# Moving one weight block between attention heads, and three smaller reorderings, in a two-model fp32 kernel

## What was changed

Four edits. (1) The first block of `w_o`'s first group (chunks 0 to 3) is issued in the head loop before the transposes of head 6, and the phase itself then issues only the second block. (2) In first groups, all blocks but the last one use the order of later groups: all wide products, then the low ones, with the wait for each input chunk kept. (3) In `w_pg3`, VectorE evicts the gate's product before it splits the weight block of `j == 1`, as it did in `w_pg1` and `w_pg2`. (4) ScalarE's queue issues the two output transfers of the second token tile, SyncE's queue those of the first.

```diff
             for h in range(2):
-                for t in range(NT):
-                    sp.wait_ge(scaled_act if t else scaled_dve, h + 1)
-                    sp.dma_start(out[0][t * P:(t + 1) * P, h * D // 2:(h + 1) * D // 2],
-                                 out_tok[:, t, h * D // 2:(h + 1) * D // 2]).then_inc(s_out, 16)
+                sp.wait_ge(scaled_dve, h + 1)
+                sp.dma_start(out[0][0:P, h * D // 2:(h + 1) * D // 2],
+                             out_tok[:, 0, h * D // 2:(h + 1) * D // 2]).then_inc(s_out, 16)
...
-            def product_group(p, g, i, per, first):
+            def product_group(p, g, i, per, first, part=None):
 
                 bank = (p.group0 + g) % 2
-                if p.group0 + g >= 2:
+                if p.group0 + g >= 2 and (part is None or 0 in part):
                     pe.wait_ge(val_done, lin(p.group0 + g - 1, per, i))
...
-                for j, kn in enumerate(p.kns):
+                for j in range(len(p.kns)) if part is None else part:
+                    kn = p.kns[j]
...
-                    if p.halves(g) and not first and j % 2 == 0:
+                    rows = p.halves(g) and not (first and ends)
+
+                    def input_there(kk, c):
+                        if first and c == 0:
+                            pe.wait_ge(ready, p.ready + p.k0[j] + kk + 1)
+
+                    if rows and j % 2 == 0:
                         if F:
                             pe.wait_ge(hi_done, lin(s + 1, RING if i is not None else 0, i))
                         else:
                             pe.wait_ge(lo_done, lin(s + 1, RING if i is not None else 0, i))
                         for kk, c in places:
+                            input_there(kk, c)
                             high(kk, c, False)
...
-                    elif p.halves(g) and not first:
+                    elif rows:
                         pe.wait_ge(lo_done, lin(s + 1, RING if i is not None else 0, i))
                         for kk, c in places:
+                            input_there(kk, c)
                             low(kk, c, False)
...
-                        product_group(p, g, None, 0, g == 0)
+                        product_group(p, g, None, 0, g == 0, part=[1] if p.name == "w_o" and g == 0 else None)
...
+                        if i == MLA_H:
+                            product_group(by["w_o"], 0, None, 0, True, part=[0])
                         if i - 2 < MLA_H:
                             mla_head(i - 2, "pT")
...
                 act_fn(part, part, ACT.Copy, scale=rstd_tok[:, 1:2]).then_inc(scaled_act, 1)
+                act.wait_ge(scaled_act, h + 1)
+                act.dma_start(out[0][P:T, h * D // 2:(h + 1) * D // 2], part).then_inc(s_out, 16)
...
-                            if p.name in ("w_pg1", "w_pg2") and j == 1:
+                            if p.name in ("w_pg1", "w_pg2", "w_pg3") and j == 1:
                                 evacuate(p, g, None, 0)
...
-                        if p.name not in ("w_pg1", "w_pg2"):
+                        if p.name not in ("w_pg1", "w_pg2", "w_pg3"):
                             evacuate(p, g, None, 0)
```

More of the change, by code:

```diff
@@ L636, in product_group @@
                             k = p.k0[j] + kk
-                            if first and c == 0:
-                                pe.wait_ge(ready, p.ready + k + 1)
+                            input_there(kk, c)
                             st, en = k == 0, k == nk - 1
```

## The program it belongs to

```python
for i in range(DEPTH_2):
    h = h + FFN_RES_WEIGHT * swiglu_ffn(rmsnorm_2(h, ffn_norm1[i]), ffn1_w1[i], ffn1_w3[i], ffn1_w2[i])
    m = rmsnorm_2(h, mix_norm[i])
    ...
        h = h + mla(m, positions, mla_w_a[j], mla_q_norm[j], mla_kv_norm[j],
                    mla_w_uq[j], mla_w_ukv[j], mla_w_o[j])
    h = h + FFN_RES_WEIGHT * swiglu_ffn(rmsnorm_2(h, ffn_norm2[i]), ffn2_w1[i], ffn2_w3[i], ffn2_w2[i])
return rmsnorm_2(h, final_norm)

def mla(h, positions, ...):
    ...
        p = jax.nn.softmax(jnp.where(mask[None, None], s, -jnp.inf), axis=-1)
        outs.append(jnp.einsum("bhqk,bkhd->bqhd", p, v[:, :q1]))
    o = jnp.concatenate(outs, axis=1)
    return o.reshape(o.shape[0], seq, N_HEADS * V_HEAD) @ w_o
```

## Baseline

| | |
|---|---|
| median of 3 runs | 1507.54 us (1507.5 to 1509.26) |
| the profiled execution: its time, its span | 1508.31 us, 1506.6 us |
| TensorE busy | 1483.1 us (98%), granted clock 0.999 |
| VectorE, ScalarE busy | 1140.3 us (76%), 748.1 us (50%) |
| chain of waits | TensorE lines 606, 612, 647: 30%, 15%, 12% |
| `w_o`'s first matmul; end of its first group's 16th low product | 1288.81 us; about 1294.4 us |
| last matmul ends; both scalings begin; first output DMA issued | 1499.0 us; 1501.58 us; 1502.10 us |
| four output issues on SyncE's queue together | 1.82 us |
| DMA rate in 1503 to 1504, 1504 to 1505, 1505 to 1506 us | 383, 377, 275 GB/s |

### One profiled run, no edit

The page is one execution under the profiler, slowest core; times in us unless marked ns, Lnnn a source line. Parts: engine busy times, 40 slices in busy tenths (PEclk is TensorE's granted clock), DMA queues, the critical chain, the costliest instruction groups (busy, mean ns, idle before and its releaser), DMA issues.

```text
span 1506.6 us, 25207 instructions
## 1 busy us (share of the span) xinstructions
PE 1483.1 (98%) x9770; PEld 1328.2 (88%) x9770; DVE 1140.3 (76%) x1521; ACT 748.1 (50%) x1011; POOL 39.8 (3%) x77
## 2 busy tenths in 40 slices
PE   8999999999999999999999999999999999999997
PEld 6889899998888988888986988899888998888887
DVE  6877766799865688787876977678776698887754
ACT  5645446444433475554544555345544444555443
POOL 1000000200000000000121000000000000000000
PEclk9999999999999999999999999999999999999999
DMA  7646664566656566656632666567665664466553
GB/s 235 175 126 180 184 180 150 162 184 183 194 182 189 161 184 192 185 154 188 216 113 72 186 189 190 159 191 210 187 191 154 199 162 147 126 183 193 165 170 114
DMA packets 268919, 260.12 MB, mean 173 GB/s; under 512 B 15702, under 2 KB 267172, under 8 KB 268826
## 3 DMA queue, kind: packets, MB, share of 16 engines
q1 hardware_dynamic: 267120, 256.41, 57.1%
q0 software_dynamic: 1072, 1.98, 0.6%
q10 hardware_dynamic: 634, 0.44, 0.1%
HBM read 257.73 MB, written 1.07 MB: 172 GB/s over the span
## 4 chain that ended last, share of the span: by engine, by line
PE 60%; DVE 2%; issue 1%; ACT 1%; DMA 0%; ACTq 0%; DVEq 0%
PE ps L606 30%; PE ps L612 15%; PE ps L647 12%; PE misc L861 2%; DMA raw<-in_mla_w_o_dram 0%; PE misc L806 0%; PE misc L679 0%; PE misc L683 0%; PE ps L861 0%; DVE wsplit L1273 0%; PE ps L836 0%; DVE plain L1349 0%; DVE parts L1302 0%; DVE parts L1301 0%; DVE plain L1335 0%
## 5 line engine op out<-in xcount | busy, mean ns | idle before, releaser
L1273 DVE TENSOR_TENSOR wsplit<-raw,wsplit 128x1024 fp32r<-128x1024 f32 (+2 forms) x532 | 584.9, 1130 | 104.7 <-ACT wsplit L997 94.6
L997 ACT CAST wsplit<-raw 128x1024 fp32r<-128x1024 f32 (+2 forms) x532 | 495.5, 970 | 176.0 <-DMA raw<-in_ffn_w_dram 85.8
L606 PE MATMUL ps<-xa,wsplit 128*128 128x512 f32 x1552 | 398.8, 393 | 0.3 <-PE misc L704 0.3
L606 PEld LDWEIGHTS ps<-xa,wsplit 128*128 128x128 f32 x1552 | 285.2, 188 | 59.7 <-DVE val L1323 1.4
L606 PE MATMUL ps<-parts,wsplit 128*128 128x512 f32 x1068 | 288.8, 394 | 4.7 <-DVE parts L1302 2.8
L606 PEld LDWEIGHTS ps<-parts,wsplit 128*128 128x128 f32 x1068 | 196.4, 188 | 46.0 <-issue 2.7
L1025 ACT COPY lohalf<-ps 128x512 f32<-128x512 f32 x152 | 89.1, 586 | 291.4 <-PE ps L606 236.9
L612 PE MATMUL ps<-xa,wsplit 128*128 128x256 f32 x1552 | 232.7, 282 | 0.0
L612 PEld LDWEIGHTS ps<-xa,wsplit 128*128 128x128 f32 x1552 | 211.6, 191 | 6.7
L1323 DVE TENSOR_TENSOR val<-ps,lohalf 128x512 f32<-128x512 f32 x152 | 105.1, 692 | 146.1 <-ACT lohalf L1025 145.5
L612 PE MATMUL ps<-parts,wsplit 128*128 128x256 f32 x1068 | 178.9, 282 | 0.0
(11 more groups left out here) (273 smaller groups left out, 996.4 us busy)
## 6 DMA issues: line engine op xcount, KB each, us to landing
raw<-in_ffn_w_dram SPq DMA_DIRECT2D x176, 512.0 KB, 3.8
raw<-in_w_in_dram SPq DMA_DIRECT2D x76, 512.0 KB, 3.7
raw<-in_ffn_w_dram SPq DMA_DIRECT2D x96, 384.0 KB, 3.1
raw<-in_w_mlp_dram SPq DMA_DIRECT2D x64, 512.0 KB, 3.6
raw<-in_conv_w_pw_dram SPq DMA_DIRECT2D x24, 512.0 KB, 3.4
raw<-in_ffn_w_dram SPq DMA_DIRECT2D x32, 256.0 KB, 3.1
raw<-in_w_o_gla_dram SPq DMA_DIRECT2D x8, 512.0 KB, 3.4
raw<-in_w_out_dram SPq DMA_DIRECT2D x8, 512.0 KB, 3.4
```

Of the source, the lines that this page charges most:

```text
L606: return mm(ps[:, bank, c, :], still, both.rearrange("p h t -> p (h t)"), start=p.k0[j] + kk == 0, stop=end, skip_group_check=True)
L997: nc.scalar.copy(wsplit[:, slot, 0:kn, 0, 0:p.width], raw[:, slot, 0:kn, 1, 0:p.width]).then_inc(hi_done, 1)
L1273: TT(wsplit[:, slot, 0:kn, 1, 0:p.width], raw[:, slot, 0:kn, 1, 0:p.width], wsplit[:, slot, 0:kn, 0, 0:p.width].bitcast(F32), ALU.subtract ...
```

## Forecast, written ahead of the run

TensorE, busy for 98% of the span, was taken to bound the kernel. Savings of 1.6 (block), 2.0 (wide rows), 0.4 (gate) and 0 us (output) sum to 4.0 us: 1507.5 - 4.0 = 1503.5 us, range 1501.8 to 1506.0 us.

## Timing with the edit

The kernel needs nearly the same time, 0.16% less.

| | before | changed |
|---|---|---|
| median, lowest to highest, 12 runs each | 1509.27 us, 1507.44 to 1510.65 | 1506.34 us, 1505.68 to 1507.89 |
| ratio of changed to before | | 0.9984, 95% interval 0.9976 to 0.9992 |
| profiled execution: time, span | 1508.31 us, 1506.6 us | 1506.44 us, 1504.7 us |
| mean granted clock of the profiled execution | 0.999 | 0.998 |

The kernel is faster by 0.16%, by the ratio some 2.4 us; the medians differ by 2.93 us. A second set of executions of the two gave 0.9976 (0.9968 to 0.9985), some 3.6 us, with medians 3.08 us apart, so 3 us is a fair middle. Two things differ from the forecast of 1503.5 us: the kernel before itself took 1.7 us more in these runs than the 1507.54 us that the forecast started from, and the gain is smaller than the 4.0 us forecast.

A forecast was written before the change was run, and what follows sets the result against it.

The forecast's parts named there:

- the convolution's output product, whose inputs come late, gains nothing: In the first group of the convolution's output product, the new order of products was to save nothing.
- The block between the heads: Before the transposes of heads 6 and 7, w_o's block fills TensorE idle times of 1.41 and 0.36 us: 1.6 us saved.
- Wide rows: In first groups, about 380 wide and low pairs ordered by kind save 0.0055 us each: 2.0 us taken.
- Gate eviction: In ffn1_up0's first group the 1.38 us wait goes, but most comes back at chunk 6's wait: 0.4 us saved.
- Output: At the output transfers, a second queue hardly helps and ScalarE's second scaling stands behind an issue: 0 us.

## Looking back

### Why the prediction was wrong, and where it was right

**The main cause.** The forecast was a gain of 4.0 us; measured were 0.9984 (0.9976 to 0.9992) and, in a second set, 0.9976, so 2.4 to 3.6 us. The edits do take away the work and waits that were counted on, 4.4 us by the traces, but the wide order (all wide high products of a block first, then the low ones) in the first group of the convolution's output product gives 1.3 to 1.4 us back through TensorE's clock; 4.4 less 1.4 is the 3 us by which the medians differ. The alternating order spread the eight products of chunks 0 and 1 over the time until chunks 2 and 3 arrive, so TensorE stood idle for 0.80 us there. The wide order holds the four low ones back, TensorE stands idle for 1.13 us after 1.65 us shortly before, and the granted clock was then found at 0.50 for the rest of the block: 5.83 us instead of 4.44 us for the same matmuls, and 5.95 us in a second profile. Three matmuls without use in that gap brought it back to 4.44 us in the very same order, at a clock of 1.00, and the kernel to 0.9973 of the kernel before; with this group put back to the alternating order and all else changed it was 0.9974 and 0.9965. The Trainium skill says on the page "TensorE: Matmul & The Clock Gate" (Part 1) that the gate passes half the pulses after idleness and the full 2.4 GHz when busy; the clock of 0.50 right behind the two waits agrees, and so does 1.00 with the second of them filled.

**What failed in the prediction.** The step "the convolution's output product, whose inputs come late, gains nothing". It took the late inputs as a reason for zero: the last product ends when the inputs let it. At full clock that holds, 4.44 us in both orders. What the longer idle time does to the clock was left out, and no term of the sum stood for a fall. The runs showed a term of -1.3 to -1.4 us in its place in both profiled executions of the changed kernel.

**How sure this is.** That the low clock costs this time, and that filling the gap or putting the order back goes with full clock there, is seen in profiles: two with the loss, and three without it. How often it comes is known only by a weaker sign. Of 24 executions of the changed kernel 12 had a mean granted clock of 0.997 or less, of 28 executions with the gap filled or the order put back none, and of 50 of the kernel before three. The mean is no count of falls, for it also takes in the idle stretch behind the last matmul, where the granted clock goes to 0.50 (in the profile of the changed kernel it is 0.50 from 1503 to 1504 us, with no matmul running): both profiled executions with the fall in this group stand at 0.998, and so does one with the group put back that had its one fall near 32 us, behind small matmuls and no listed idle time. Eight of the 24 stand at 0.996, which is at least some 10.5 us at 0.50 by an estimate from the mean and the span, more than the 7.9 us behind the start of the last matmul; so the clock fell in these while TensorE had work. Within the changed kernel the 12 with the lower means were not longer (median 1506.06 us against 1506.34 us). With the wide order in this group alone it was 2 of 10, the profile of it had full clock with the same idle time, and the time was 1.0004 (0.9994 to 1.0013). So the low clock is made likely and not certain by the idle time, and why it came more often together with the other edits stays open. The mean loss is also less certain than its existence: run side by side, the changed kernel and the one with the group put back had means of 1506.06 and 1503.99 us, 2.1 us apart, with intervals of their ratios that overlap.

**The starting point.** The forecast was given as 1503.5 us, range 1501.8 to 1506.0 us, on a base of 1507.54 us, the median of three runs. The base of the later runs was 1509.27 us, and 1506.34 us lies 0.3 us above the range. With 4.0 us taken from 1509.27 us it would have been 1505.3 us, and with the measured 2.9 us taken from 1507.54 us it would have been 1504.6 us: either error alone stays inside the range, and only the two together leave it. The kernel before ranged from 1507.44 to 1510.65 us. A part of that is probably the start: four small matmuls near 10 us, which no edit touches, took 1.10 us in the profile of the kernel before and 2.04 us in that of the changed one, whose start was 1.7 us longer in all. Another may be late weights: in two of eight profiles, of different kernels, a block of FFN weights came late near 1024 us and TensorE lost 1.4 and 1.0 us. The kernel before has one profile only, so neither is shown for its own spread. A range from 1.7 us below to 2.5 us above was too narrow for a base that itself moves by 3 us.

**The block between the heads: right, priced too low.** The forecast was 1.6 us: 1.77 us of idle time before the transposes of heads 6 and 7, less 0.2 us. It is 2.13 us, alone as well as with the other edits (alone 0.9990, 0.9981 to 0.9999, in which 1.6 us would lie as well; the 2.13 us are read from the start times). Without the block TensorE took 5.58 us from head 4's last values to `w_o`; with it 6.17 us, of which the block itself is 2.88 us. So the heads needed 3.29 us and 2.29 us had been idle, not 1.77 us. A listed idle time begins at the modelled end of a matmul, while in a full stream the next one starts before that end: with the block in place head 4's last values start at 1283.71 us and last 0.61 us, and the block starts behind them at 1284.07 us, 0.25 us before that end. Twice this is the difference. And the last head's values came 1289.24 - 1287.94 = 1.30 us after its transposes, within the time that head 6's values fill, so little was given back.

**Wide rows: right, a little less.** The forecast was 2.0 us: about 380 pairs of a wide and a low product change from alternation to an order by kind, at 0.0055 us each. It is 1.7 us. In `ffn1_down0` the group went from 15.55 to 15.35 us, where 40 pairs at 0.0055 us are 0.22 us. What was priced from one group holds roughly for all. With 2.13 us for the block, 0.54 us for the gate and 0 for the output the terms that the forecast had make 4.4 us against 4.0 us; that they come so near is in part luck, since 0.5 us too little on the block stands against 0.3 us too much here.

**Gate eviction: right.** Forecast 0.4 us of the 1.38 us that the first group of `ffn1_up0` waits, since chunk 6 of the same group has a chain of its own through VectorE. The wait of 1.38 us went, the wait for chunk 6 grew from 0.53 to 1.64 us, and by the start times of the matmuls 0.54 us were left.

**Output: right.** Forecast 0. From the start of the last matmul to the end it is 7.86 us before and 7.87 us after. The first transfer is issued at the same distance, and the highest rate was 383 GB/s before and after. The second queue did not bring the last issue forward: it began 1.39 us after the first issue, as against 1.37 us on one queue, because ScalarE's second scaling now began 0.43 us later, behind ScalarE's own first issue. The Trainium skill's page "DMA: Bandwidth & Descriptors" ("Issuing engines are not separate DMA queues") says that several issuing engines save only the time of issuing; the unchanged rate of 383 GB/s agrees.

### What to carry to other kernels

When an edit regroups matmuls whose inputs arrive late, don't only ask whether the last one ends at the same time; ask how TensorE's idle time is now spread, and look at the granted clock of that stretch in more than one execution. Keep the order that fills the wait, or fill it with matmuls without use: three of them brought the group from 5.83 us back to 4.44 us here. For gains of 2 to 4 us in 1500, count them on matmul starts in two traces, where each edit shows to 0.1 us; look at more than one profile, since stretches without an edit moved by 0.5 us in MLA and by 1.4 us behind a late block of weights. And give the forecast as a difference, since the base alone moved by 3 us.

### What was not expected of the hardware

- 1.13 us of idle time behind 1.3 us of work and 1.65 us of idle time was followed by a granted clock of 0.50 in both profiles of the changed kernel; in another kernel with 1.12 us behind the same work it stayed at 1.00.
- The low clock lengthened the convolution product's group by 1.39 and 1.51 us, and the place near 32 us by 1.4 us; TensorE worked there without a pause while the clock was low. Near 32 us it fell with no idle time listed for the matmuls ahead of it, behind six matmuls with weights of 33 rows and 4 columns.
- The start is 1.3 to 2.0 us longer in four of the eight profiles than in the other four: the matmuls run at full rate by 10.4 us or, by their durations, at half rate until 13 to 14.5 us. The Trainium skill says on "TensorE: Matmul & The Clock Gate" (Part 1) that the length of the slow start varies from run to run of one kernel, and these traces agree.
- In alternation a wide and a low product took 0.353 us together, sorted by kind 0.348 us; in the first group of `w_o` alternation cost only 0.347 us in the profile before, and in the profile with the convolution's order alone, where this group is the same code, it cost 0.354 us. Why a pair costs less in one execution isn't known.
